# Second norm, transposes and router per token tile between the out products; expert stage in one program with the routing stage; final residual split in two

## The edit

Three things change. First, PE issues the out products of tiles 0 and 1, then sets the turning of tile 0, the out products of tile 2 and the turning of tile 1 between each other, and runs the router and part of the first shared product on the first two tiles before the third is turned; ACT and DVE follow the same order (norm of a tile right after its residual, `second_h` per tile). Second, the fourth block's buffers are opened ahead of the third block, and both are one program: ACT makes `Hh`, DVE makes `Hl`, the constants of the gates and the slots of the first batch within the routing stage, with waits of their own in place of the meeting of all engines. Third, `g2b` is fetched before the last down weights, and the gating of all tiles (`gated`) is apart from the addition to `X` (`to_residual`), which follows the last `down`. Some buffers are moved. Functions that only move to another place are left out of the diff.

```diff
-        x_new = at(o_V, D).rearrange("p (b n) -> p b n", b=2)
+        x_new = at(o_W + 6144, D).rearrange("p (b n) -> p b n", b=2)
         hs = at(o_W + 3072, 2 * TOK).rearrange("p (f t) -> p f t", f=2)
-        X = at(o_W, NT * D).rearrange("p (j n) -> p j n", j=NT)
+        XR = at(o_W, NT * D).rearrange("p (j n) -> p j n", j=NT)
...
-        w_s2 = at(o_T, 2048).rearrange("p (c n) -> p c n", c=2)
+        w_s2 = at(o_W + 8192, 2048).rearrange("p (c n) -> p c n", c=2)
...
+
+        first_stages.close()
+        sb_W = ctx.enter_context(nc.sbuf_tensor("sb_W", [P, 6144], F32))
+        sb_Y = ctx.enter_context(nc.sbuf_tensor("sb_Y", [P, 4 * D], F32R))
+        sb_S = ctx.enter_context(nc.sbuf_tensor("sb_S", [P, NT * SLOTS], F32R))
+        sb_ST = ctx.enter_context(nc.sbuf_tensor("sb_ST", [P, 4 * TOK], F32R))
+        sb_g = ctx.enter_context(nc.sbuf_tensor("sb_g", [P, NT * 2 * GW], F32R))
+        sb_fin = ctx.enter_context(nc.sbuf_tensor("sb_fin", [P, 2048 - NT * 2 * GW], F32))
+        sb_H = ctx.enter_context(nc.sbuf_tensor("sb_H", [P, 2 * NT * D], F32R))
+        assert (o_U - o_W, top[0] - o_U) == (6144 + 4 * D + NT * SLOTS + 4 * TOK, 2048 + 2 * NT * D)
...
                             load(sp, units, expert_id(sp, place))
                 sp.wait_ge(dram_out, 48)
+                sp.wait_ge(S_ok, 1)
+                sp.wait_ge(sy_mm, 2 * NT)
...
+
+                sp.dma_start(fin_g, i["final_norm_g"].partition_broadcast(P)).then_inc(fin_in, 16)
+                for b in range(1, NB):
+                    gate_up(b, 0)
+                    gate_up(b, 1)
+                    downward(b, 0)
+                    gate_up(b, 2)
+                    downward(b, 1)
+                    gate_up(b, 3)
+                    if b == NB - 1:
+                        kind, r = LAST_USER[N_UNITS - 1]
+                        sp.wait_ge(dict(h=h_mm, d=y1_mm)[kind], r + 1)
+                        for r in range(2):
+                            sp.dma_start(g2b[:, r, :], ada_dram[r, 5 * D:6 * D].partition_broadcast(P)).then_inc(g2_in, 16)
+                    downward(b, 2)
+                    downward(b, 3)
...
+                for u in (UNITS_SB, UNITS_SB + 1):
+                    kind, r = LAST_USER[u]
+                    sp.wait_ge(dict(h=h_mm, d=y1_mm)[kind], r + 1)
+                sp.dma_start(X, x2_dram).then_inc(fin_in, 16)
...
                 pe.wait_ge(pr_ok, KC)
-                for j in range(NT):
-                    for n in range(2):
-                        if 2 * j + n >= 2:
-                            pe.wait_ge(x2_ok, 2 * j + n - 1)
-                        for m in range(KC):
-                            ins = nc.tensor.matmul(bank[4 + n][:, :], GLT[:, m, j * P:(j + 1) * P], w_o[:, m, 512 * n:512 * n + 512],
-                                                   start=m == 0, stop=m == KC - 1)
-                        ins.then_inc(o_mm, 1)
-                for j in range(NT):
+
+                def out_rows(j, n):
+                    if 2 * j + n >= 2:
+                        pe.wait_ge(x2_ok, 2 * j + n - 1)
+                    for m in range(KC):
+                        ins = nc.tensor.matmul(bank[4 + n][:, :], GLT[:, m, j * P:(j + 1) * P], w_o[:, m, 512 * n:512 * n + 512],
+                                               start=m == 0, stop=m == KC - 1)
+                    ins.then_inc(o_mm, 1)
+
+                def normed_turned(j):
                     pe.wait_ge(n2_xn, j + 1)
                     for h in range(2):
                         if j:
...
-                for c in range(KC):
-                    ins = nc.tensor.matmul(bank[0][0:E, 0:TOK], w_r[:, c, :], hT[:, c, :], start=c == 0, stop=c == KC - 1)
-                ins.then_inc(r_mm, 1)
-
-                pe.wait_ge(ws_in, 32)
-
-                def shared_hidden(f, k, c0, c1):
+                two, last = slice(0, 2 * P), slice(2 * P, TOK)
+
+                def router(cols):
+                    for c in range(KC):
+                        ins = nc.tensor.matmul(bank[0][0:E, cols], w_r[:, c, :], hT[:, c, cols], start=c == 0, stop=c == KC - 1)
+                    ins.then_inc(r_mm, 1)
+
+                def shared_hidden(f, k, c0, c1, cols=slice(0, TOK), done=True):
                     w = (w_s1, w_s3)[k]
                     for c in range(c0, c1):
-                        ins = nc.tensor.matmul(bank[2 + 2 * f + k][:, 0:TOK], w[:, c, f:FE:2], hT[:, c, :],
...
+                    if c1 == KC and done:
                         ins.then_inc(sh_mm, 1)
 
-                shared_hidden(0, 0, 0, 2)
+                for j in range(2):
+                    out_rows(j, 0)
+                    out_rows(j, 1)
+                normed_turned(0)
+                out_rows(2, 0)
+                normed_turned(1)
+                out_rows(2, 1)
+                pe.wait_ge(n2_hT, 4)
+                pe.wait_ge(wr_in, 48)
+                router(two)
+                pe.wait_ge(ws_in, 32)
+                shared_hidden(0, 0, 0, 4, two)
+                normed_turned(2)
+                shared_hidden(0, 0, 4, KC, two, done=False)
+                pe.wait_ge(n2_hT, 6)
+                router(last)
+                shared_hidden(0, 0, 0, KC, last)
                 pe.wait_ge(r_sg, 1)
                 for j in range(NT):
                     ins = nc.tensor.transpose(bank[1][:, j * E:(j + 1) * E], lgT[:, j * P:(j + 1) * P], ident[0:E, 0:E])
                 ins.then_inc(r_T, 1)
-                shared_hidden(0, 0, 2, KC)
                 shared_hidden(0, 1, 0, KC)
-                shared_hidden(1, 0, 0, 4)
+                shared_hidden(1, 0, 0, KC)
 
                 def shared(m):
                     j, n = divmod(m, 2)
...
                                  ).then_inc(pos_mm, 1)
-                shared_hidden(1, 1, 0, KC)
+                shared_hidden(1, 1, 4, KC)
                 pe.wait_ge(sh_ok, 1)
                 pe.wait_ge(sel_ok, POSM_READY)
                 for x, v in enumerate((posM, GT)):
...
-        first_stages.close()
...
-        with nc.Block() as block:
-            @block.sync
-            def _(sp):
...
-                            load2(sp, (3 * k + 2,), expert(k))
-
-                for u in range(UNITS_SB, N_UNITS):
-                    kind, r = LAST_USER[u]
-                    sp.wait_ge(dict(h=h_mm, d=y1_mm)[kind], r + 1)
-                for r in range(2):
-                    sp.dma_start(g2b[:, r, :], ada_dram[r, 5 * D:6 * D].partition_broadcast(P)).then_inc(fin_in, 16)
-                sp.dma_start(X, x2_dram).then_inc(fin_in, 16)
...
@@ -1780,6 +1596,8 @@
                     for c in range(KC):
                         if c == 1:
                             wait_last(pe, y_low, rd(2))
+                            if B.first:
+                                pe.wait_ge(pos_ok, 1)
                         if c >= 2:
                             pe.wait_ge((xt_act, xt_dve)[c % 2], bt(4, c // 2))
                         for x, part in enumerate((Hh, Hl)):
@@ -1790,6 +1608,8 @@
                                                        start=j == 0 and x == 0, stop=j == NT - 1 and x == 1)
                         ins.then_inc(gather_mm, 1)
                     pe.wait_ge(gates_ok, bt(1, 1))
+                    if B.first:
+                        pe.wait_ge(sy_ok, 2 * NT + 2)
                     hidden(0)
                     if not B.first:
                         scatter(B, -6, 0, (2, 3) if B.tail or B.b > 1 else (1,))
@@ -1818,6 +1638,61 @@
...
+                squares2(0)
+                act.wait_ge(n2_g, 1)
+                h2_rows(0)
+                squares2(1)
+                h2_rows(1)
+                squares2(2)
+                h2_rows(2)
+                act.wait_ge(r_mm, 2)
+                nc.scalar.activation(lgT, bank[0][0:E, 0:TOK], ACT.Sigmoid).then_inc(r_sg, 1)
+                for f in range(2):
+                    act.wait_ge(sh_mm, 2 * f + 1)
+                    nc.scalar.activation(hs[:, f], bank[2 + 2 * f][:, 0:TOK], ACT.Silu).then_inc(sh_si, 1)
+                    if f == 0:
+                        act.wait_ge(H_ok, 3)
+                        for j in range(NT):
+                            nc.scalar.activation(Hh[:, j], H[:, j], ACT.Copy).then_inc(h_high_ok, 1)
+                for j in range(NT):
+                    for n in range(2):
+                        act.wait_ge(sy_mm, 2 * j + n + 1)
+                        nc.scalar.activation(ACC[:, j, 512 * n:512 * n + 512], bank[6 + n][:, :], ACT.Copy).then_inc(sy_ok, 1)
...
                         down(1)
 
-                for j in range(NT):
-                    nc.scalar.activation(Hh[:, j], H[:, j], ACT.Copy).then_inc(h_high_ok, 1)
                 batches(act, body)
...
+
+                def second_h(j):
+
+                    dve.wait_ge(n2_T, 2 * j + 2)
+                    r = 0 if j == 0 else 1
+                    step(tt(xn[:, j], xn[:, j], gs2b[:, r], ALU.mult))
```

(247 more changed lines are left out.)

459 lines of the change are left out of this document (178 added, 281 removed).

## What the kernel has to compute

```python
h = rms_norm(x, p["norm1_g"]) * (1.0 + sc1) + sh1
...
x = x + g1 * (merged.astype(x.dtype) @ p["w_out"])
h = rms_norm(x, p["norm2_g"]) * (1.0 + sc2) + sh2
x = x + g2 * moe(h, p["w_router"], p["router_bias"], p["w1"], p["w3"], p["w2"], p["ws1"], p["ws3"], p["ws2"])
...
y = rms_norm(x, final_norm_g)

def moe(h, ...):
    scores = sigmoid(x @ w_router)           # (T, 64); top 4 of 8 groups, then top 6 experts
    ...
    act = silu(x @ w1[e]) * (x @ w3[e]) * gates[:, e]
    routed = sum over e of act @ w2[e]
    shared = (silu(x @ ws1) * (x @ ws3)) @ ws2
```

## Where the time went without the edit

| | |
|---|---|
| median of 3 runs | 1001.49 us (1001.08 to 1003.55) |
| the profiled execution: its own time, its span | 1000.73 us, 998.9 us |
| busy: PE, PEld, DVE, ACT, POOL | 898.0, 489.4, 411.2, 194.8, 99.9 us |
| mean granted TensorE clock, share of full speed | 0.953 |
| moved from and to memory | 272.52 MB, mean 273 GB/s |

### Profiler output for the unedited kernel

The page is one execution under the profiler, slowest core; times in us unless marked ns, Lnnn a source line. Parts: engine busy times, 40 slices in busy tenths (PEclk is TensorE's granted clock), DMA queues, the critical chain, the costliest instruction groups (busy, mean ns, idle before and its releaser), DMA issues.

```text
span 998.9 us, 14344 instructions
## 1 busy us (share of the span) xinstructions
PE 898.0 (90%) x5664; PEld 489.4 (49%) x5664; DVE 411.2 (41%) x1006; ACT 194.8 (20%) x422; POOL 99.9 (10%) x100
## 2 busy tenths in 40 slices
PE   2879998999998999979799999899899899899873
PEld 2545767655675554436535345245245245345332
DVE  4695495797021133255323343233223223223137
ACT  4123325100213000150311111211211211211212
POOL 0499970000000000000000000000000000000000
PEclk9678999999997999979899999999999999999996
DMA  9995136120408503012987999999999999999971
GB/s 257 345 368 228 44 127 212 43 85 0 185 20 323 211 1 126 1 63 80 426 345 311 423 425 427 425 426 427 426 426 424 414 425 426 427 425 401 379 320 63
DMA packets 50088, 272.52 MB, mean 273 GB/s; under 512 B 5729, under 2 KB 14343, under 8 KB 21535
## 3 DMA queue, kind: packets, MB, share of 16 engines
q1 hardware_dynamic: 48706, 267.31, 66.1%
q10 hardware_dynamic: 1312, 4.25, 1.4%
HBM read 268.30 MB, written 3.24 MB: 272 GB/s over the span
## 4 chain that ended last, share of the span: by engine, by line
PE 35%; DMA 9%; DVE 3%; SPq 2%; issue 1%; ACT 1%; DVEq 0%
PE bank L1752 15%; PE bank L1789 7%; PE bank L1728 7%; PE bank L1773 5%; DMA sb<-w 4%; DMA sb_W<-w 3%; DMA sb_W<-x_dram 2%; SPq L1129 1%; DVE sb L1911 1%; SPq L1135 0%; ACT sb_Y L1841 0%; DVE sb_W L1978 0%; DVE sb L1977 0%; DVE sb_H L2095 0%; ACT sb L1836 0%
## 5 line engine op out<-in xcount | busy, mean ns | idle before, releaser
L1752 PE MATMUL bank<-sb 128*32 128x512 f32 (+2 forms) x1312 | 188.5, 604 | 12.5 <-DMA sb<-w 6.5
L1752 PEld LDWEIGHTS bank<-sb 128*32 128x32 f32 (+2 forms) x1312 | 56.1, 115 | 110.9 <-issue 110.0
L1728 PE MATMUL bank<-sb_Y,sb_ST 128*128 128x512 f32 x312 | 84.9, 423 | 11.5 <-DVE sb_Y L2013 9.1
L1773 PE MATMUL bank<-sb 128*32 128x512 f32 (+2 forms) x552 | 87.4, 596 | 4.7 <-ACT sb L1836 4.7
L750 PE MATMUL bank<-early 128*128 128x384 f32 x256 | 82.8, 486 | 0.0
L1789 PE MATMUL bank<-sb_S,sb_H 128*128 128x512 f32 (+1 forms) x336 | 75.8, 386 | 6.9 <-ACT sb_H L1868 4.0
L1911 DVE TENSOR_TENSOR sb<-sb,bank 128x512 f32<-128x512 f32 x78 | 53.7, 688 | 62.4 <-PE bank L1728 61.2
L1728 PEld LDWEIGHTS bank<-sb_Y,sb_ST 128*128 128x128 f32 x312 | 56.2, 196 | 45.9 <-issue 20.9
L1789 PEld LDWEIGHTS bank<-sb_S,sb_H 128*128 128x128 f32 x336 | 60.8, 195 | 24.6 <-issue 5.5
L1752 PE MATMUL bank<-sb_W,sb 128*32 128x512 f32 (+1 forms) x160 | 61.2, 635 | 4.9 <-DMA sb<-w 4.9
L750 PEld LDWEIGHTS bank<-early 128*128 128x128 f32 x256 | 48.6, 190 | 33.9 <-issue 0.2
(11 more groups left out here) (289 smaller groups left out, 1104.1 us busy)
## 6 DMA issues: line engine op xcount, KB each, us to landing
sb<-w SPq DMA_DIRECT2D x161, 1024.0 KB, 17.1
sb_W<-w SPq DMA_DIRECT2D x31, 1024.0 KB, 19.5
sb<-w_ada SPq DMA_DIRECT2D x15, 1024.0 KB, 9.1
early<-w_in SPq DMA_DIRECT2D x12, 1024.0 KB, 7.9
early<-w_ada SPq DMA_DIRECT2D x9, 1024.0 KB, 25.5
sb<-w_out SPq DMA_DIRECT2D x1, 4096.0 KB, 17.2
sb<-ada_dram SPq DMA_DIRECT2D x6, 512.0 KB, 15.5
early<-w_proj_s SPq DMA_DIRECT2D x1, 2560.0 KB, 15.4
```

Source lines behind the costliest of these rows:

```text
L1728: ins = nc.tensor.matmul(bank[m % 2][:, :], ST[:, p, j * P:(j + 1) * P], YR[:, x, p % 2, 512 * h:512 * h + 512], start=p == ps[0] and x == ...
L1752: ins = nc.tensor.matmul(bank[2 + p % 2][c0:c0 + w, :], XT[:, c, P * p + c0:P * p + c0 + w], gate_up_weights(units)[:, :, c, :], start=c = ...
L1773: ins = nc.tensor.matmul(bank[y_bank[p][h]][c0:c0 + w, :], hidT[:, f, c0:c0 + w], down_weights(units)[:, f, 512 * h:512 * h + 512], start= ...
```

## Expected

The prediction took the kernel as bound by what precedes the expert weights, and from 550 us on by the weights; stream 12 us plus end 6 us made 18 us, 1001.5 to 983.5 us, range 977 to 991 us.

## On the chip

Change in run time: -2.4%.

The changed kernel took 978.1 us, median of five runs (976.29 to 979.04), against 1001.49 us before (1000.17 to 1003.55 over five runs): a ratio of 0.9759, 95% interval 0.9742 to 0.9776, or 23.4 us less. The time lies in the range given, in its fast part. The profiled execution took 976.53 us with a span of 974.7 us; its mean granted clock was 0.971 (before 0.953), and it moved the same 272.52 MB.

The account below looks back on a forecast made before the run.

Parts of the forecast that it names:

- The selection: Out products, turning and router: covering PE's idle time brings the first count and first weight transfers about 6 us earlier.
- The release of the first weights: First gather: with `Hh`, `Hl` and slots made earlier it starts at about 479.5 us, units released 12.8 us earlier.
- What the stream keeps: Expert weight stream: 6 us by its earlier start, the rest from 9.5 us of empty transfer time, counted as 12 us.
- That time is kept only if start and release both move: Ahead of the weight stream: time gained is kept only if first transfer and first unit release both move forward.
- The fear that only the 6 us of the start would be kept: Weight stream, a weaker miss: it keeps only the 6 us of its earlier start, 989.5 us; no separate chance given.
- The end: After the last `down`: with gating done before, the last residual comes at 975.8 in place of 981.8 us, 6 us.
- The strongest way to the other side: Out products: PE waits on DVE's norms and bank releases, expert numbers some 5 us later, 1005 us; slower had chance 0.03.

## Afterwards

### Why the prediction was right in direction and short in one term

The kernel became 23.4 us faster, 1001.49 to 978.1 us (a ratio of 0.9759, 0.9742 to 0.9776); 983.5 us was forecast, 18 us less. The main cause: the stream of expert weights, which saturates the transfer engines until close to the end, begins to be released 17 us earlier, and this is kept whole, since the transfers start 6.5 us earlier and had 10 us of empty time between 500 and 550 us (shares of 0.85, 0.81 and 0.36 in three stretches of 10 us, against 1.01 when full): the mark, the one product between 700 and 730 us that waits for a transfer, came 17.2 us earlier. A second cause, 6 us, lies in the last 35 us.

**The selection, forecast 6 us earlier: held.** The first count of the router's selection moved from 461.31 to 454.83 us and the first weight transfer from 468.17 to 461.69 us, 6.5 us each. The work that was to cover PE's idle time did: in the stretch from 425 to 450 us PE was busy 24.19 us in place of 18.65, and the granted clock was 1.00 in place of 0.80.

**The release of the first weights, forecast 12.8 us earlier: 17.1 us, the mis-sized term.** The prediction moved the shared expert's products ahead of the first gather by the same 6 us as the selection and expected the gather at 479.5 us in place of 492.2 us (12.7 us, not 12.8); it started at 475.71 us. Those products moved by 9 us (their last one ended at 485.3 and now 476.3 us): 6.5 us with the first count, and the rest since eight matmuls fewer stand behind that count, a group that takes 2.85 us. The other 8 us are not the meeting of the engines as such but the work that stood behind it: with the high and low parts, constants and slots made late again, but still in one program, the first gather stopped 3.61 and 2.10 us and the first release came 8.2 us later; the kernel took 985.86 us. With the third stage alone put back into its old order the first release came 9.0 us later, and the kernel took 988.92 us. The two make up the whole 17.1 us.

**What the stream keeps, forecast 12 us: about 17 us.** The rule behind it, that the earlier start and the empty time together are the most that can be kept, held to within 0.7 us: 6.5 us of start and 10.0 us of empty time (forecast 6 and 9.5) make 16.5, and the mark moved by 17.2 us. The sum was short because the release was thought to be the smaller of the two; it counted 12 us, 0.8 us below its own release, and gave no reason. That time is kept only if start and release both move is too strong: with the start as late as before, the earlier releases alone moved the mark by 11.1 us. Two runs show where each counts. A start 7.6 us later in the kernel before changed nothing (1001.06 us, a ratio of 0.9988, 0.9972 to 1.0005), as its releases were the later limit; a start 6.9 us later in the changed kernel, with its first release unchanged, moved the mark by 6.2 us and the time to 985.21 us. The fear that only the 6 us of the start would be kept did not come true: the mark moved by 17.2 us, and by 8.4 us less in the run with the high and low parts made late, whose start was as early.

**The end, forecast 6 us: 6.3 us.** From the last down product to the last residual it was 16.6 us, now 10.3 us. Counted from the last hidden product, the one ahead of the down products, it is 4.6 us, as it ran at a lower clock in the changed kernel's trace and took 8.77 us in place of 7.07 us. The gating of all three tiles lies ahead of the last down copies, and the three additions take 3.73 us. (The forecast's own terms, 970.3 us, three additions of 1.23 us and 1.6 us, make 975.6 us, not 975.8.) With the old end put back (the order of DVE's work and the late fetch of the gate), it was 15.9 us from the last down product to the last residual, PE again waited 8.41 us ahead of the last scatter, and the kernel took 985.35 us. One detail differs from the forecast: DVE's additions no longer wait for the residual rows, which land at about 951.2 us (issued at 930.15, 21.0 us to landing), but for the last down copy, which ended at 952.75 us.

**The strongest way to the other side** was that PE would wait for DVE's norms between the out products. It did not: PE was busy 25.00 of the 25 us from 400 to 425 us, as before, since the norm of a tile is done while the next out products run: the second tile's normed rows were ready at 421.5 us, while the first half of the third tile's out products ran from 416.3 to 423.4 us.

A saturated transfer stream needs two questions, when the first transfer starts and when the first buffer is released, and here the later one set the time. The Trainium skill ("DMA: Bandwidth & Descriptors", "Bandwidth") puts the ceiling of the fabric at 435 GB/s, and at about 358 GB/s what each core gets when both cores of a memory domain stream. This trace, of one core running alone, agrees with the first: single stretches of 50 us between 600 and 900 us moved 421 to 427 GB/s.

### What to carry to other kernels

Read a dip in a saturated stream as a credit: its empty transfer time plus the earlier start (here 10.0 and 6.5 us) bounds what earlier releases can win, and a delay of the start is free as long as the credit lasts (here 7.6 us were). When the releases move, move the whole chain ahead of them on the engine that releases, not only the event that calls for the data, and size it by that engine's last work ahead of the first release. After such a change look which limit binds next: here both did, to within 0.7 us, so a further gain should need an earlier start and earlier releases together; no run here tries that.

### What was not expected of the hardware

Short waits ahead of a stage cost more than their length through the clock. In the changed kernel with the high and low parts made late, PE waited 3.61 and 2.10 us around the first gather, the granted clock of the stretch from 480 to 490 us was 0.66 of full speed, from 484 to 488 us 0.50, the lower level of 1.2 GHz, and the same 48 matmuls took 8.5 us of PE time (0.59 and 7.93) against 6.56 us in the changed kernel, whose clock stayed at 1.00. The Trainium skill ("TensorE: Matmul & The Clock Gate", "What's actually happening") tells that a gate passes only a part of the clock's pulses depending on how busy PE has lately been; the fall after the two waits agrees. How much is lost differs between the traces: with waits of 4.01 and 1.91 us the kernel before needed 8.1 us for these matmuls, and with 4.19 and 1.90 us, in the run of it with a later start of the transfers, 9.4 us, which put its first release 1.3 us later.
